# First loads of a four-layer decoder step: x loaded into its own place, conditioning weights as row tiles, another order

## The diff under test

Every x tile gets its own semaphore and is loaded by one of five early groups of DMAs straight into the columns of the array where the transposed x will stand, as eight 128-column pieces in a row; TensorE transposes it from there, and the copies write the result back over it. The conditioning weights are loaded in tiles of 256 rows by 1024 columns, where they were 1024 rows by 256 columns, and a group of eight output chunks is accumulated over four tiles in one PSUM bank, which is cleared by a matmul with zeros and held until the fourth tile. Bias and scale are then applied to eight chunks in one instruction. The weights of the grouped matmul are loaded first. The first three blocks' x transposes and the first two blocks' norm sums come ahead of the conditioning, and in layer 0 the pipeline has an empty stage between pooling and projection and asks for further conditioning tiles from its seventh step on. The pool history rows are loaded into R0 and R2.

```diff
+    plan.start()
     p.start()
+    load(("grp", 0, 0))
+    xload(0)
+    p.condition()
+    xload(1)
+    norm_a((0, 0))(0)
+    xload(2)
+    norm_a((0, 0))(1)
+    p.columns()
     ada_need(0, 1)
     p.load_pmat()
-    before = xload
...
+        if i == 0:
+            plan.pool(i)
+            p.pool_prep(i)
+            pipeline([xload] + n1 + [pool(i), later, outproj(i)] + n2, i, 6)
...
         def ada_tile(i, t):
-            tile = ("ada", i, t)
-            for oc in range(2):
-                ch = 2 * t + oc
-                p = bank(("ada", i, ch), (sg.mod_new, (i, ch)))
-                weights(tile)
-                w.wait_ge(*sg.cond_new.at(0))
-                for k in range(8):
-                    ins = pe.matmul(ps[:, p, 0:17], wcols(tile)[:, k, oc * 128:(oc + 1) * 128], scT[:, k, :],
-                                    start=k == 0, stop=k == 7)
-                ins.then_inc(*sg.acc.up("ada", i, ch))
+            tile, m, quarter = ("ada", i, t), t // 4, t % 4
+            p = bank(("ada", i, m), (sg.mod_new, (i, m)), keep=True)
+            weights(tile)
+            w.wait_ge(*sg.cond_new.at(0))
+            if quarter == 0:
+                w.wait_ge(*sg.ones_new.last())
+                pe.matmul(ps[:, p, 0:136], ones_m[:, :], zeros[:, :], start=True, stop=False)
+            for j in range(2):
+                for oc in range(8):
+                    ins = pe.matmul(ps[:, p, oc * 17:(oc + 1) * 17], wrows(tile)[:, j, oc * 128:(oc + 1) * 128],
+                                    scT[:, 2 * quarter + j, :], start=False, stop=quarter == 3 and j == 1 and oc == 7)
+            ins.then_inc(*sg.acc.up("ada", i, t))
+            if quarter == 3:
+                banks.drop(("ada", i, m))
...
-                    ins = pe.transpose(ps[:, p + half, c * 128:(c + 1) * 128],
-                                       stage[q][:, (4 * half + c) * 128:(4 * half + c + 1) * 128], ident)
+                    ins = pe.transpose(ps[:, p + half, c * 128:(c + 1) * 128], xT[:, 4 * half + c, cfg.cols(tt)], ident)
...
-            elif kind == "down":
-                pool.dma_start(out=wrows(tile), in_=ffn_w_down[i, t * 256:(t + 1) * 256, :].rearrange(
-                    "(j p) n -> p j n", p=128)).then_inc(*sg.slot_in[s].up(tile, by=16))
+            elif kind in ("down", "ada"):
+                src = ffn_w_down[i, t * 256:(t + 1) * 256, :] if kind == "down" else w_ada[
+                    i, (t % 4) * 256:(t % 4 + 1) * 256, (t // 4) * 1024:(t // 4 + 1) * 1024]
+                pool.dma_start(out=wrows(tile), in_=src.rearrange("(j p) n -> p j n", p=128)).then_inc(
+                    *sg.slot_in[s].up(tile, by=16))
...
         def start():
-            sync.dma_start(out=cstt[:, :], in_=cst[:, :]).then_inc(*sg.consts_in.up("cst", by=16))
+            sync.dma_start(out=cstt[:, :], in_=cst[:, :]).then_inc(*sg.cst_in.up("cst", by=16))
+            sync.dma_start(out=R1[0:NS, :], in_=xs[:, :]).then_inc(*sg.x_in["s"].up("s", by=16))
+            x_tiles(0)
+            sync.dma_start(out=R2[0:1 + NS, :], in_=cc[:, :]).then_inc(*sg.cc_in.up("cc", by=16))
+            x_tiles(1)
             for name, nrows in segs:
...
+            x_tiles(2)
+
+        def columns():
+            late = ("ada", 0, 4)
+            w.wait_ge(*sg.slot_in[plan.slot.get(late, 0)].at(late))
+            x_tiles(3)
+            x_tiles(4)
+
+        def x_tiles(b):
+            for tt in cfg.tiles(b):
+                sync.dma_start(out=xT[:, :, cfg.cols(tt)], in_=xp[tt * 128:(tt + 1) * 128, :].rearrange(
+                    "p (c n) -> p c n", c=8)).then_inc(*sg.x_in[tt].up(tt, by=16))
```

More of the change, by code:

```diff
@@ L115 @@
     start: Callable = skip
+    condition: Callable = skip
+    columns: Callable = skip
     load: Callable = skip
@@ L227, in ada_ahead, with pipeline @@
             ada_pop(n)
-    def pipeline(stages, i):
+    def pipeline(stages, i, first=0):
         for step in range(len(order) + len(stages) - 1):
-            if i is not None:
+            if i is not None and step >= first:
                 ada_ahead(i, 2)
@@ L235, in pipeline, with stage, later @@
                     stage(order[step - k])
+    begun = set()
     def xload(b):
-        for tt in cfg.parts(b):
-            plan.xload(tt)
-            p.xload(tt)
+        if ("x", b) not in begun:
+            begun.add(("x", b))
+            for tt in cfg.parts(b):
+                p.xload(tt)
     def norm_a(key):
-        return lambda b: p.norm_a(key, b)
+        def stage(b):
+            if (key, b) not in begun:
+                begun.add((key, b))
+                p.norm_a(key, b)
+        return stage
+    def later(b):
+        pass
     def norm_b(i, wh):
@@ L267, in stage @@
             if b == order[0]:
-                load(("grp", i, 0))
-                plan.scale(i)
+                if i:
+                    load(("grp", i, 0))
                 p.pool_weights(i)
@@ L355, in walk @@
         n2 = [norm_a((i, 1)), norm_b(i, 1)]
-        if i % 2 == 0:
+        if i == 0:
+            plan.pool(i)
+            p.pool_prep(i)
+            pipeline([xload] + n1 + [pool(i), later, outproj(i)] + n2, i, 6)
+        elif i % 2 == 0:
+            plan.pool(i)
             p.pool_prep(i)
@@ L384, in __init__ @@
         self.before = {}
-        self.stage = {}
         self.out = {}
@@ L409, in earlier, with start, pool @@
         return [past[0].at(*past[1])] if past else []
[L411 to L418, removed]
+    def start(self):
+        for region in ("R2a", "R2b"):
+            self.use(region, "cc", self.sg.acc, "cc")
+        self.use("R3", "columns", self.sg.acc, "cv", 2)
+        self.use("R1", ("x", "s"), self.sg.acc, "xin", "s", 0)
+    def pool(self, i):
+        for region in ("R0a", "R0b", "R2a", "R2b"):
+            self.use(region, ("hist", i), self.sg.acc, "hist", i)
         self.use("R1", ("scale", i), self.sg.grp_scaled, i, 1)
@@ L468, with __init__ @@
 class Signals:
-    def __init__(self, nc, stack):
+    def __init__(self, nc, stack, NTT):
         def new(name):
@@ L478, in __init__ @@
         self.y_read = new("y_read")
-        self.consts_in = new("consts_in")
+        self.cst_in = new("cst_in")
+        self.cols_in = new("cols_in")
+        self.cc_in = new("cc_in")
         self.pmat_in = new("pmat_in")
         self.slot_in = [new("slot_in%d" % s) for s in range(NSLOT)]
-        self.x_in = [new("x_in%d" % q) for q in range(2)]
+        self.x_in = {tt: new("x_in_%s" % tt) for tt in ["s"] + list(range(NTT))}
         self.hist_in = [new("hist_in%d" % q) for q in range(2)]
@@ L532, in every @@
     def every(self):
-        return ([self.acc, self.sq_read, self.y_read, self.consts_in, self.pmat_in, self.scale_in, self.ws_in,
+        return ([self.acc, self.sq_read, self.y_read, self.cst_in, self.cols_in, self.cc_in, self.pmat_in, self.scale_in, self.ws_in,
                  self.cb_in, self.out_hist, self.out_np, self.out_ns, self.out_v, self.cond_new, self.xa_new,
@@ L538, in every @@
                  self.stat_new, self.vn_new, self.wk_new, self.prod, self.y_new, self.yv_new]
-                + self.slot_in + self.x_in + self.hist_in + self.out_y)
+                + self.slot_in + list(self.x_in.values()) + self.hist_in + self.out_y)
 def last_read(cfg, tile):
@@ L546, in last_read @@
     return {
-        "ada": ("ada", i, 2 * t + 1),
+        "ada": ("ada", i, t),
         "grp": ("z", i, cfg.NTT - 1, 1),
@@ L633, in build_program @@
     pmat = sb("pmat_sb", [128, 12 * 128], BF16)
+    zeros = sb("zeros", [128, 136], BF16)
     pl16 = sb("pl16", [128, 8, 16], BF16)
@@ L645, in build_program @@
     WsT = R3.bitcast(BF16).rearrange("p (g t) -> p g t", g=8)
-    hist = [wk[:, 6 + t, 0:2048].bitcast(F32) for t in range(2)]
+    hist = [R0, R2]
     ident = cstt[:, 0:128]
@@ L651, in build_program @@
     E0 = cstt[:, 352:480]
-    sg = Signals(nc, st)
+    sg = Signals(nc, st, NTT)
     plan = Plan(cfg, sg)
@@ L662, in cvcol, with cvcols @@
         return colv[:, o:o + 1]
+    def cvcols(name, row):
+        o = cvoff[name] + row
+        return colv[:, o:o + 8].unsqueeze(2).broadcast_to([128, 8, 17])
     def wcols(tile):
@@ L709, in weights @@
             w.wait_ge(*sg.slot_in[plan.slot[tile]].at(tile))
-        def start():
-            w.wait_ge(*sg.consts_in.last())
+        def columns():
+            w.wait_ge(*sg.cst_in.last())
+            w.wait_ge(*sg.cols_in.last())
             for t in range(NCVT):
@@ L717, in start, with condition @@
                     *sg.acc.up("cv", t))
+        def condition():
             p = bank(("cc",), (sg.cond_new, (0,)))
+            w.wait_ge(*sg.cst_in.last())
+            w.wait_ge(*sg.cc_in.last())
             for c in range(8):
@@ L723, in ada_tile @@
         def ada_tile(i, t):
-            tile = ("ada", i, t)
-            for oc in range(2):
-                ch = 2 * t + oc
-                p = bank(("ada", i, ch), (sg.mod_new, (i, ch)))
-                weights(tile)
```

(64 more changed lines are left out.)

## What the kernel has to compute

```python
def _adaln(c, w, b):
    m = jax.nn.silu(c) @ w + b
    return jnp.split(m[:, None, :], 6, axis=-1)
...
for i in range(DEPTH):                      # 4 layers, D = 1024
    sh1, sc1, g1, sh2, sc2, g2 = _adaln(c, w_ada[i], b_ada[i])   # w_ada[i]: 1024 x 6144
    h = _rmsnorm(x, norm_mix[i]) * (1 + sc1) + sh1
    if i % 2 == 0:                          # causal means over 2, 4, 8, 16 rows, grouped matmul, matmul
        out = _pool_mixer(h_ext, pool_valid, pool_w_grp[j], pool_scale[j], pool_w_out[j])
    else:                                   # chunked spatial gating
        out, v = _gmlp_mixer(h, ...)
    x = x + g1 * out
    h = _rmsnorm(x, norm_ffn[i]) * (1 + sc2) + sh2
    ff = (jax.nn.silu(h @ ffn_w_gate[i]) * (h @ ffn_w_up[i])) @ ffn_w_down[i]
    x = x + g2 * ff
return _rmsnorm(x, norm_final), ...
```

## The kernel as it stood

| | us |
|---|---|
| lowest of the three timed runs | 3000.93 |
| the profiled execution | 3002.54 |
| its span on the slowest core | 3000.8 |
| TensorE busy with matmuls | 2682.5 (89%) |
| VectorE busy | 1267.2 (42%) |
| ScalarE busy | 747.1 (25%) |
| software queue (weights) | 137.77 MB, 35.9% of 16 engines |
| hardware queue (x, constants, outputs) | 24.72 MB, 2.7% of 16 engines |

### One profiled run, no edit

How to read it: one execution, slowest core, us unless ns; L and a number is a source line. 1 busy time by engine, 2 the same in 40 slices (tenths; PEclk the granted TensorE clock), 3 DMA queues, 4 the chain that set the end, 5 groups by cost and what they waited for, 6 DMA issues and landing times.

```text
span 3000.8 us, 48049 instructions; the slowest of 8 cores (2991.4 to 3000.8 us)
## 1 busy us (share of the span) xinstructions
PE 2682.5 (89%) x16951; PEld 1557.5 (52%) x16951; DVE 1267.2 (42%) x2951; ACT 747.1 (25%) x1460; POOL 226.6 (8%) x273
## 2 busy tenths in 40 slices
PE   1587999999879899999978799999977989999996
PEld 1354555555565455555544455555555545555543
DVE  1366333243674533323365524233476452423245
ACT  0434311101540431110153610101262061010122
POOL 2001001101001000110100010101000000000000
PEclk9688999999989999999989899999999999999985
DMA  9735455445105244545410352735412122222202
GB/s 162 138 44 87 55 75 64 60 61 77 23 9 76 35 50 68 64 65 76 57 23 1 51 80 34 92 57 64 57 22 35 23 29 43 29 44 28 36 23 92
DMA packets 247872, 165.57 MB, mean 55 GB/s; under 512 B 5267, under 2 KB 230987, under 8 KB 247610
## 3 DMA queue, kind: packets, MB, share of 16 engines
q0 software_dynamic: 238928, 137.77, 35.9%
q1 hardware_dynamic: 8714, 24.72, 2.7%
HBM read 291.39 MB, written 10.67 MB: 101 GB/s over the span
## 4 chain that ended last, share of the span: by engine, by line
PE 79%; DVE 6%; ACT 6%; issue 5%; DMA 3%; DVEq 0%; SPq 0%; ACTq 0%; POOL 0%; POOLq 0%
PE ps L919 21%; PE ps L925 21%; PE ps L938 20%; PE ps L907 7%; PE ps L894 4%; ACT sq L992 2%; DMA arena<-xp 2%; PE ps L951 1%; ACT hT L1020 1%; PE ps L858 1%; PE ps L761 1%; DVE small L1282 1%; DVE tmp L1167 1%; PE ps L731 1%; DVE wk L1301 1%
## 5 line engine op out<-in xcount | busy, mean ns | idle before, releaser
L919 PE MATMUL ps<-hT,wsl 128*128 128x512 bf16 (+3 forms) x3520 | 691.1, 340 | 0.0
L925 PE MATMUL ps<-hT,wsl 128*128 128x512 bf16 (+3 forms) x3520 | 687.3, 338 | 0.0
L1342 DVE TENSOR_TENSOR wk<-ps,sq 128x512 bf16<-128x512 f32 (+3 forms) x440 | 257.8, 588 | 938.3 <-PE ps L925 926.3
L938 PE MATMUL ps<-wk,wsl 128*128 128x512 bf16 (+3 forms) x3520 | 626.7, 341 | 23.0 <-DVE xT L1182 17.0
L1073 ACT ACTIVATE sq<-ps 128x512 bf16<-128x512 f32 (+3 forms) x440 | 225.7, 516 | 1431.6 <-PE ps L919 1431.4
L1182 DVE SCALAR_TENSOR_TENSOR xT<-ps,mod,xT 128x512 f32<-128x512 f32 (+2 forms) x640 | 404.9, 642 | 325.6 <-PE ps L938 246.8
L938 PEld LDWEIGHTS ps<-wk,wsl 128*128 128x128 bf16 x3520 | 346.0, 99 | 296.2 <-issue 30.1
L925 PEld LDWEIGHTS ps<-hT,wsl 128*128 128x128 bf16 x3520 | 344.9, 98 | 271.5 <-issue 2.7
L919 PEld LDWEIGHTS ps<-hT,wsl 128*128 128x128 bf16 x3520 | 343.4, 98 | 272.6 <-issue 4.7
L992 ACT ACTIVATE sq<-xT 128x512 bf16<-128x512 f32 (+3 forms) x360 | 168.2, 537 | 451.1 <-PE ps L761 290.4
L907 PE MATMUL ps<-wk,wsl 128*128 128x512 bf16 (+3 forms) x1280 | 230.2, 341 | 7.4 <-DVE xT L1182 7.2
(11 more groups left out here) (96 smaller groups left out, 1237.7 us busy)
## 6 DMA issues: line engine op xcount, KB each, us to landing
wsl<-w_ada POOLq DMA_DIRECT2D x96, 512.0 KB, 13.8
wsl<-ffn_w_gate POOLq DMA_DIRECT2D x44, 512.0 KB, 9.0
wsl<-ffn_w_up POOLq DMA_DIRECT2D x44, 512.0 KB, 10.8
wsl<-ffn_w_down POOLq DMA_DIRECT2D x44, 512.0 KB, 9.3
arena<-xp SPq DMA_DIRECT2D x16, 512.0 KB, 8.6
wsl<-gmlp_w_in POOLq DMA_DIRECT2D x16, 512.0 KB, 12.1
yp<-arena SPq DMA_DIRECT2D x16, 512.0 KB, 2.6
wsl<-pool_w_out POOLq DMA_DIRECT2D x8, 512.0 KB, 9.3
```

Source lines behind the costliest of these rows:

```text
L919: ins = pe.matmul(ps[:, pg, 0:n], wcols(("gate", i, t))[:, k, fc * 128:(fc + 1) * 128], hT[:, k, span(b)], start=k == 0, stop=k == 7)
L925: ins = pe.matmul(ps[:, pu, 0:n], wcols(("up", i, t))[:, k, fc * 128:(fc + 1) * 128], hT[:, k, span(b)], start=k == 0, stop=k == 7)
L938: ins = pe.matmul(ps[:, p, 0:n], wrows(tile)[:, kk % 2, oc * 128:(oc + 1) * 128], wk[:, kk, span(b)], start=kk == 0, stop=kk == nk - 1)
L1342: dve.tensor_tensor(out=wk[:, wc, span(b)], in0=ps[:, banks.place.get(("up", i, t, fc, b), 0), 0:n], in1=sq[:, sq_ring.place.get(("silu", ...
```

## Forecast, written ahead of the run

The prediction took the start as bound by a chain of loads that starves TensorE; of 133 us idle about 55 come back, 3001 - 55 = 2946 us, range 2905 to 2988.

## Timing with the edit

Faster: a run takes 0.68% less time than it did.

The changed kernel takes 0.9932 of the time before (95% interval 0.9919 to 0.9944): 2980.9 us instead of 3000.6, 20 us faster, where 55 were forecast. Runs in which one die was clearly disturbed are left out of every ratio, and a time given beside a ratio is the median of the runs that are left. The profiled execution took 2981.87 us.

The account below looks back on a forecast made before the run.

Parts of the forecast that it names:

- starved and not bound: In the first 400 us TensorE is busy 267.4 us and idle about 133, so time taken there shortens the whole.
- a PSUM bank held longer: A PSUM bank held through each conditioning group may cost a few us; the work behind the start and matmul count stay.
- Of 133 us of idle time I take back about 55: TensorE's idle time in the first 400 us shrinks by about 55 us, taking the whole from 3001 to 2946 us.
- the first normed block near 75 us, the first projection near 120 us: Expected marks at the kernel's start, with the fill of the pipeline still slow in between.
- three x tiles ahead of the first block: In the load phase only three x tiles are needed for the first block; the columns come behind seven.
- the price of packets: At the start, 71 ns per 512-byte packet: x 73 us against 22, conditioning weights some 16 us against 36.
- about 30 us worse: The load phase stays DMA-limited and costs about 30 us more engine time over all of x.
- The rival: Small x packets crowd out weights in shared DMA engines, extra 51 us on the chain: about 3005 us; no separate chance.

## Review

### Why the forecast of 2946 us was wrong in size and right in direction

**Main cause of the measured 20 us.** x and the conditioning weights now land at the same time, where they landed one after the other. Before, TensorE waited first for the conditioning vectors (cc), then for the conditioning weights, then for x tile by tile through two stages. Its waits in the first 330 us (us in total, times, longest):

```profile
PE ps L750 <- DMA arena<-xp: 34.7, 7, 8.4
PE ps L731 <- DMA wsl<-w_ada: 25.7, 8, 5.1
PE ps L716 <- DMA arena<-cc: 21.3, 1, 21.3
```

and in the changed kernel:

```profile
PE ps L792 <- DMA xT<-xp: 35.4, 8, 14.5
PE ps L772 <- DMA wsl<-w_ada: 22.0, 4, 12.6
```

It waits as long for x as before, but the vectors and the first seven tiles of weights land under that wait. The 21.3 us for the vectors are gone, while the waits for weights grow by some 9 us (the 22.0 above and 12.8 at another line, together 34.8). All its waits in that stretch fall from 129.0 to 110.7 us. In the first 75 us it works for 29.2 us instead of 14.9, and the first normed block comes at 86.5 us instead of 122.2.

With the early transposes and norm sums put back behind the conditioning, the kernel took 2987.2 us, 13 less than before the change; with them ahead, 2980.9 us, 20 less; with the conditioning weights put back into column tiles, 2981.5 us. So about two thirds of the gain are there without the early transposes, about one third comes with them, and none is found for the row tiles. That the two thirds are the early landing of x is read from the waits. No run put x's way through two stages back alone, and none undid the bias for eight chunks in one instruction.

**Right: starved and not bound, and it ends where TensorE's queue starts.** The forecast held that TensorE is starved at the start, so that what is taken there shortens the whole. The lead at the first feed-forward matmul, 26.3 us, is 20.5 us at the end, with 2679.6 us of TensorE work against 2682.5. In all eight changed versions that were run, the slowest core reaches that matmul between 266.2 and 287.9 us and takes 2694.9 to 2699.2 us from there. Before the change it took 2693.0 from there. The forecast left the work behind the start as it was, but for a few us for a PSUM bank held longer; some 6 us are lost there, with row tiles and with column tiles, and their cause stays open.

**Wrong: "Of 133 us of idle time I take back about 55".** 17.6 us of it were taken back in the first 400 us. Two parts of the missing 35 us are shown, and both are slots. The weights of the grouped matmul, loaded first, take one of eight slots, so the eighth conditioning tile is issued only when TensorE has read the first, at 69.7 us, and lands at 84.0. With that load put back behind the eight tiles the kernel took 2971.0 us, some 10 us less. And since further conditioning tiles are asked for only from the seventh step of the pipeline, the slots stay full, GpSimd issues nothing from 86 to 156 us, and TensorE waits 22.2 us for conditioning tiles between 150 and 250 us, where it waited for none before. With the tiles asked for from the fourth step this was 6.1 us, and the kernel took 2971.8 us. Both together gave 2965.1 us, 35 us below the kernel before. The forecast had no term for the slots, though the diff moved the group's load and set the step from which tiles are asked for.

**Wrong: "the first normed block near 75 us, the first projection near 120 us".** The 75 us were what the kernel does when the slot is free (75.2 and 76.3 us in two runs), and even there the agreement is in part luck: the forecast counted three x tiles ahead of the first block, while in these runs the conditioning stood behind the eleventh and started at 70.0 and 71.1 us. With the late tile it was 86.5. The 45 us from there to the projection had no ground: the kernel before already needed 60 (122.2 to 182.3), the changed one 70 (86.5 to 156.4), and with both slot limits lifted it was 79 (75.2 to 154.5). The mark itself was the wrong one, too: with the empty stage between pooling and projection taken out, the first projection came at 137.8 us, and the first feed-forward matmul 6.4 us later than in the changed kernel. What is left of the miss with both slot limits lifted is 19 us. Some of it is the time lost behind the first feed-forward matmul; the rest should lie in this fill, which was not taken apart further.

**Wrong in the price of packets, on both sides.** The forecast took 71 ns for every 512-byte packet, from weights that are read as 1 KB and turned to half of it on the way: 73 us of engine time for x in pieces instead of 22 as rows, and 16 us instead of 36 for eight conditioning tiles. In the first 200 us of the changed kernel the two queues (q0 the weights, q1 x and the rest) have these packets, MB and shares of 16 engines:

```profile
q0 software_dynamic: 10016, 11.93, 42.7%
q1 hardware_dynamic: 17712, 10.50, 21.1%
```

For x that is 21.1% of 16 x 200 us over 17712 packets: 38 ns each, 39 us for x in place of 73. With eight of the sixteen x tiles as whole rows the share of that queue in the first 100 us fell only from 41.8 to 39.7%, 2.1 us for each of 16 engines, where the forecast's price makes 25 us for these eight. On the other side, column tiles in place of row tiles meant 9,183 packets more in the first 100 us, for twelve tiles. They raised the weights' queue from 53.3 to 62.7%, 9.4 us for each engine or some 6 for eight tiles in place of 20, and cost the kernel nothing that can be measured. The forecast's "about 30 us worse" was thus too much, and the two errors worked against each other. None of these prices is what one packet costs an engine alone: with column tiles the shares of the two queues add up to 107.9%, so the times of packets overlap.

Whether bytes are the limit of the start is not shown. In 100 us the changed kernel moved 18.14 MB, the one with column tiles 18.12 and the one with half of x as rows 19.02, but GpSimd issued nothing for 54 to 60 of these us. A slot's 512 KB are bf16, as the kernel declares it, and come from 1 MB of the memory's float32 (the description of the kernel before has the 512 KB in float32). So the 7.65 MB of weights counted in 100 us and 10.44 MB of the other loads are 25.7 MB read, 257 GB/s on this core.

The Trainium skill, page "DMA: Bandwidth & Descriptors", section "Specifications", gives 512 bytes as the smallest transfer at line rate. This case agrees as far as it goes: four times larger packets moved 18.14 MB of all loads in 100 us against 18.12; it is no measure of the rate, since the slots held the loads back. The same section gives a limit of about 358 GB/s from memory for a core; the 257 GB/s here are below that, and no run shows what keeps them there.

**The rival was not it.** The forecast's way to no gain was that small x packets crowd out the weights and cost 51 us on the chain, for 3005 us. The kernel took 2980.9. With eight of the sixteen x tiles as whole rows it took 2974.7 us, 6 us less, and the first normed block moved by 5.5 us at most. But the pieces are not free: the chain up to 51 us is SyncE issuing them, and the conditioning, which started at 25.0 us before, starts at 68.6, behind the eleventh x tile. All of x as rows was not tried.

### What to carry to other kernels

Before pricing an earlier load, count the buffers that it competes for: a load moved to the front takes a slot from the tile that everything waits for, and an engine that issues in order stops at the first full slot, for 60 and 70 us here, and in the second of these gaps the DMA engines ran dry (busy share 0.00 from 125 to 150 us). Price the fill of a pipeline from the kernel's own marks (first normed block to first projection), and measure the lead at a point behind which the busiest engine hardly waits, not at the first start of the next stage. Larger packets gained nothing here, where the same bytes arrived in the same time.

### What was not expected of the hardware

Issuing one x tile in 512-byte pieces on the hardware queue held SyncE for up to 16.2 us in the changed kernel, at a DMA share of 0.92, and seven such issues took until 44 us. With the first tiles as rows of 4 KB seven were issued by 7 us. The packets themselves differ by queue: 38 ns for 512 bytes on the hardware queue in the first 200 us of the changed kernel, 71 ns for the software queue's, which turns float32 to bf16, in the kernel before. Both are shares of time divided by packets, and packets overlap.

Starting a stage earlier can make the next one later: with the empty stage taken out, the first projection came 18.6 us sooner and the first feed-forward matmul 6.4 us later.
